# A transformer's first feed-forward with seven block products for eight, and conditioning sums spread over later stages

## What was changed

The first feed-forward uses the same code as the second: three groups with seven block products, then one direct group. Two activation slots and the sums move into the buffer of the residual X, which is stored to DRAM and loaded again around each feed-forward. The conditioning pieces of these 28 become 512 wide and 4 row blocks deep ("half sums", two per piece, 28 in all). Their loads are issued mostly by GpSimd; they are spread: 20 half sums in the first feed-forward, four in the second mixer's output product, four in the second feed-forward.

```diff
+        ada_half = [at("ada_half", "AD", [P, 4, 512]), at("ada_half_x", "X", [P, 4, 512])]
+        acc_ring = [at("ada_acc_c", "C", [P, 512])[:], at("ada_acc_s", "S2", [P, 512])[:], acc[:].rearrange("p a b -> p (a b)")]
+        def ada_buffer(n):
+
+            return ada_half[n % 2 if 10 <= n < 20 else 0]
...
@@ sync: around the groups, for both feed-forwards
+                    if g == 0:
+                        sp.wait_ge(sem("xs_ready"), NC * (BOUNDS[came_from] + 1))
+                        sp.dma_start(x_dram, X[:].rearrange("p c d -> p (c d)")).then_inc(sem("x_out"), 16)
...
+                sp.wait_ge(sem("f_product"), fast_made(st, FAST - 1, 6, 1))
+                if st == 0:
+                    sp.wait_ge(sem("ada_summed"), 40)
+                sp.dma_start(X[:].rearrange("p c d -> p (c d)"), x_dram).then_inc(sem("x_in"), 16)
...
@@ tensor: both feed-forwards
+                first_pair(came_from, t0, q0)
+                for g in range(FAST):
+                    for j in range(0 if g else 2, 4):
+                        fast_up(st, g, j)
+                        if st == 0 and g and j >= 2:
+                            (ada_rows4 if j == 2 else ada_turn4)(g - 1)
+                        if st == 1 and (g, j) == (2, 3):
+                            ada_rows4(6)
+                    for m in range(7):
+                        fast_product(st, g, m)
+                        if st == 1 and (g, m) == (2, 2):
+                            ada_turn4(6)
...
@@ scalar, direct group of the first feed-forward
+                    if st == 0 and j < 5:
+                        act.wait_ge(sem("ada_summed"), 30 + 2 * j)
+                        act.dma_start(ada_buffer(11 + 2 * j)[:], ada_cols(11 + 2 * j)).then_inc(sem("ada_in"), 16)
...
@@ scalar, second mixer's output product
+                if i < 4:
+                    act.wait_ge(sem("ada_summed"), 40 + i)
+                    act.dma_start(ada_half[0][:], ada_cols(20 + i)).then_inc(sem("ada_in"), 16)
...
@@ vector
+            def ada_half_sum(n):
+
+                unit, half = n // 2, n % 2
+                o = acc_ring[unit % 3]
...
+                w = ada_buffer(n)
+                for k in range(4):
+                    which = c_act[:, 4 * half + k:4 * half + k + 1]
+                    if half == k == 0:
+                        i = dve.tensor_scalar(o, w[:, k], which, None, ALU.mult)
+                    else:
+                        dve.drain()
+                        i = dve.scalar_tensor_tensor(o, w[:, k], which, o, ALU.mult, ALU.add)
+                i.then_inc(sem("ada_summed"), 1)
...
+                for g in range(FAST):
+                    if st == 0 and g:
+                        ada_half_sum(4 * g - 2)
+                    fast_lo(st, g, 2)
+                    if st == 0:
+                        ada_half_sum(4 * g - 1 if g else 0)
+                    if st == 1 and g:
+                        ada_half_sum(22 + 2 * g)
+                    fast_lo(st, g, 3)
+                    if st == 0:
+                        ada_half_sum(4 * g if g else 1)
+                    if st == 1 and g:
+                        ada_half_sum(23 + 2 * g)
+                    if st == 0 and g:
+                        ada_half_sum(4 * g + 1)
+                    fast_lo(st, g, 4)
+                    fast_sum(st, g, "B11", "B12")
...
@@ gpsimd
+            def ada_load(n):
+
+                pool.wait_ge(sem("ada_summed"), 20 + n - (1 if 11 <= n < 20 else 0))
+                pool.dma_start(ada_buffer(n)[:], ada_cols(n)).then_inc(sem("ada_late"), 16)
...
+                for g in range(FAST):
+                    if st == 0:
+                        for n in range(4 * g - 1 if g else 0, 4 * g + 2):
+                            ada_load(n)
+                    elif g:
+                        for n in (22 + 2 * g, 23 + 2 * g):
+                            ada_load(n)
+                    fast_acc(st, g)
+                    if st == 0:
+                        ada_load(4 * g + 2)
```

More of the change, by code:

```diff
@@ L94 @@
 FAST_IN, loads = {}, [2] * 3
-for g, buffers in enumerate(FAST_RAW):
+for g, buffers in enumerate(2 * FAST_RAW):
     for name, r in zip(FAST_NAMES, buffers):
-        if (g, name) not in ((0, "u0"), (0, "u1")):
+        if g % FAST or name not in ("u0", "u1"):
             loads[r] += 1
@@ L104, in fast_raw, with fast_low, fast_block, fast_summed @@
     return FAST_RAW[g][FAST_NAMES.index(name)]
[L107 to L124, removed]
+def fast_low(st, g, i):
+    return 31 * st + 11 * g + i - 1
+def fast_block(st, g, b):
+    return 20 * st + 8 * g - 4 + b + 1
+def fast_summed(st, g, name):
+    return 24 * st + 8 * g + FAST_SUMS.index(name) + 1
+def fast_added(st, g, m, c):
+    return 38 * st + 12 * g + 2 * m + c + 1 - (2 if m == 6 and g < FAST - 1 else 0)
+def fast_made(st, g, m, c):
+    return 42 * st + 14 * g + 2 * m + c + 1
 ADA_HEAD = 8
@@ L509, in t5_rows, with fast_in @@
                 sp.dma_start(t5_dram[:, rows], bandm[:].unsqueeze(1).broadcast_to([WH, 8, 512])).then_inc(sem("t5_out"), 16)
[L511 to L531, removed]
+            def fast_in(st, g, name, src):
+                which = FAST_IN[FAST * st + g, name][0]
+                sp.dma_start(f_raw[fast_raw(g, name)][:].rearrange("p (k n) -> p k n", n=src.shape[2]), src).then_inc(sem(which), 16)
@@ L565, in _ @@
                     tile_in(j % 2, r3(j % 2), cols(w2[:, g, :], j * 256, 256), T0["b_out"] + 4 * g + j)
-                gy_write(2 + g)
+                if g == 0:
+                    gy_write(2)
             sp.wait_ge(sem("sgu_y"), NSGU)
             gy_read(2)
[L569 to L617, removed]
@@ L1168, in _ @@
             last_pair("a_out", t0 + 2, q0 + 1, "U", g_hi, g_lo)
-            def ffn(name, first, ada):
-                t0, q0 = T0[name], N0[name] // 4
[L1173 to L1195, removed]
-                group(0, after=first)
-                with pe.Fori(1, 3) as g:
-                    group(g)
-                group(3, last=True)
-                last_pair(name, t0 + 30, q0 + 15, "U", g_hi, g_lo)
@@ L1201, in _, with fast_up @@
-            ffn("ffn0", "a_out", True)
+            def fast_up(st, g, j):
+                pe.wait_ge(sem("f_lo"), fast_low(st, g, j))
+                wh, wl = (w.rearrange("p (k n) -> p k n", k=KB) for w in fast_slot(11 * g + j))
+                for b in range(2):
+                    m, bs = 2 * (j % 2) + b, slice(b * P, b * P + P)
+                    if j == 0:
+                        pe.wait_ge(sem("f_added"), fast_added(st, g - 1, 6, b))
+                    elif j == 1:
+                        pe.wait_ge(sem("f_added"), fast_added(st, g - 1, 3, b))
+                    else:
+                        pe.wait_ge(sem("f_g"), 24 * st + 8 * g + m + 1)
+                    for k in range(KB):
+                        for i, (x, y) in enumerate([(wh, h_hi), (wh, h_lo), (wl, h_hi)]):
+                            mm = pe.matmul(bank[m][:], x[:, k, bs], y[:, k], start=(k == i == 0), stop=(k == KB - 1 and i == 2))
+                    mm.then_inc(sem("f_up"), 1)
@@ new lines, in fast_product @@
+            def fast_product(st, g, m):
+                pe.wait_ge(sem("f_lo"), fast_low(st, g, 4 + m))
+                pe.wait_ge(sem("f_a_lo"), 24 * st + 8 * g + FAST_A_LO[m])
+                wh, wl = (w.rearrange("p (k n) -> p k n", k=4) for w in fast_slot(11 * g + 4 + m))
+                ah, al = fast_a_slot(g, m)
+                begins = m < 2 or (m == 5 and g == 0)
+                for c in range(2):
+                    if m < 2:
+                        pe.wait_ge(sem("f_g"), 24 * st + 8 * g + 4 + 2 * m + c + 1)
+                    elif m != 5:
+                        pe.wait_ge(sem("f_added"), fast_added(st, g, m - 2, c))
+                    o, cs = bank[6 + c if m == 5 else 2 * (m % 2) + c], slice(c * P, c * P + P)
+                    for k in range(4):
+                        for i, (x, y) in enumerate([(ah, wh), (ah, wl), (al, wh)]):
+                            mm = pe.matmul(o[:], x[:, k, cs], y[:, k], start=(k == i == 0 and begins), stop=(k == 3 and i == 2),
+                                           skip_group_check=True)
+                    mm.then_inc(sem("f_product"), 1)
@@ new lines, in ffn, with turned @@
+            def ffn(st, name, came_from):
+                t0, q0 = T0[name], N0[name] // 4
+                first_pair(came_from, t0, q0)
[10 more added lines that the diff above has]
+                            ada_turn4(6)
+                for j in range(4):
+                    tile(t0 + 2 + j, j % 2, q0 + 1 + j // 2, h_hi, h_lo, parts=slot("WU"[j // 2], j % 2),
+                         added=fast_added(st, FAST - 1, 6, 0) if j == 0 else None)
+                    if st == 0 and j == 1:
+                        ada_rows4(2)
+                    if st == 0 and j == 2:
+                        ada_turn4(2)
+                    if st == 0 and j == 3:
+                        ada_rows4(3)
```

(201 more changed lines are left out.)

553 lines of the change are left out of this document (209 added, 344 removed).

## What the kernel has to compute

```python
def first_block(x, c, ...):
    c_act = jax.nn.silu(c)
    for i in range(2):
        mod = c_act @ ada_w[i] + ada_b[i]                 # ada_w[i]: 1024 x 6144
        sh1, sc1, g1, sh2, sc2, g2 = jnp.split(mod[:, None, :], 6, axis=-1)
        h = rmsnorm(x, norm_g[i, 0]) * (1.0 + sc1) + sh1
        y = mlstm_mixer(h, ...) if i == 0 else sgu_mixer(h, ...)
        x = x + g1 * rmsnorm(y, norm_g[i, 1])
        h = rmsnorm(x, norm_g[i, 2]) * (1.0 + sc2) + sh2
        y = jnp.square(jax.nn.relu(h @ ffn_w1[i])) @ ffn_w2[i]   # 1024 -> 4096 -> 1024
        x = x + g2 * rmsnorm(y, norm_g[i, 3])
    return x
```

## Where the time went without the edit

| | |
|---|---|
| time, median of 3 runs | 2060.5 us (2056.84 to 2061.21) |
| profiled execution | 2058.68 us, of it span 2056.9 us |
| PE busy | 2019.9 us, 98% |
| PE weight load busy | 1686.5 us, 82% |
| VectorE (DVE) busy | 1223.0 us, 59% |
| ScalarE (ACT) busy | 882.6 us, 43% |
| GpSimd (POOL) busy | 114.4 us, 6% |
| granted TensorE clock | 0.996 of full |
| DMA | 251.52 MB, mean 122 GB/s |

### Profiler output for the unedited kernel

The page is one execution under the profiler, slowest core; times in us unless marked ns, Lnnn a source line. Parts: engine busy times, 40 slices in busy tenths (PEclk is TensorE's granted clock), DMA queues, the critical chain, the costliest instruction groups (busy, mean ns, idle before and its releaser), DMA issues.

```text
span 2056.9 us, 27536 instructions
## 1 busy us (share of the span) xinstructions
PE 2019.9 (98%) x10822; PEld 1686.5 (82%) x10822; DVE 1223.0 (59%) x1805; ACT 882.6 (43%) x1300; POOL 114.4 (6%) x103
## 2 busy tenths in 40 slices
PE   6999999999999999999999999999999999999998
PEld 4898888888887888988888888876777798888887
DVE  4668857666566345655674735345579736545455
ACT  3333473424247222346454446245455545324233
POOL 0000010000001015100000001000211000000000
PEclk9999999999999999999999999999999999999999
DMA  9562337666553523333434332310132133323321
GB/s 317 164 237 92 116 109 234 196 220 202 184 174 102 164 82 103 96 73 109 161 81 127 123 98 92 121 62 11 57 105 86 42 113 103 103 82 103 103 72 72
DMA packets 225821, 251.52 MB, mean 122 GB/s; under 512 B 11026, under 2 KB 211117, under 8 KB 224805
## 3 DMA queue, kind: packets, MB, share of 16 engines
q1 hardware_dynamic: 181824, 202.45, 31.1%
q10 hardware_dynamic: 42293, 44.27, 6.6%
q0 software_dynamic: 1584, 3.15, 0.9%
HBM read 240.77 MB, written 8.42 MB: 121 GB/s over the span
## 4 chain that ended last, share of the span: by engine, by line
PE 93%; DVE 3%; DMA 1%; ACT 1%; issue 1%; DVEq 1%; SPq 0%; ACTq 0%; POOL 0%; POOLq 0%
PE bank L728 31%; PE bank L800 26%; PE bank L1282 6%; PE bank L1264 5%; PE bank L902 4%; PE bank L1414 4%; PE bank L831 2%; PE bank L972 2%; PE bank L1386 1%; PE bank L1397 1%; PE bank L1116 1%; PE bank L1361 1%; PE bank L1470 1%; PE bank L1455 1%; PE bank L1364 1%; PE bank L1237 1%
## 5 line engine op out<-in xcount | busy, mean ns | idle before, releaser
L728 PE MATMUL bank<-h_hi,w_both_hi 128*128 128x512 f32 x464 | 182.4, 393 | 0.0
L728 PE MATMUL bank<-h_lo,w_both_hi 128*128 128x512 f32 x464 | 181.2, 391 | 0.0
L728 PE MATMUL bank<-h_hi,w_both_lo 128*128 128x512 f32 x464 | 181.1, 390 | 0.0
L2259 DVE TENSOR_TENSOR w_both_lo<-raw,w_both_hi 128x2048 fp32r<-128x2048 f32 x52 | 119.1, 2290 | 68.0 <-ACT w_both_hi L1540 68.0
L2259 DVE TENSOR_TENSOR u_both_lo<-raw,u_both_hi 128x2048 fp32r<-128x2048 f32 x50 | 114.2, 2290 | 76.2 <-ACT u_both_hi L1540 76.2
L1540 ACT ACTIVATE u_both_hi<-raw 128x2048 fp32r<-128x2048 f32 x50 | 94.8, 1907 | 122.4 <-PE bank L800 77.4
L728 PE MATMUL bank<-h_hi,u_both_hi 128*128 128x512 f32 x368 | 143.5, 390 | 0.0
L728 PE MATMUL bank<-h_hi,u_both_lo 128*128 128x512 f32 x368 | 143.2, 389 | 0.0
L728 PE MATMUL bank<-h_lo,u_both_hi 128*128 128x512 f32 x368 | 143.2, 389 | 0.0
L1540 ACT ACTIVATE w_both_hi<-raw 128x2048 fp32r<-128x2048 f32 x50 | 94.8, 1907 | 95.8 <-PE bank L800 44.1
L800 PE MATMUL bank<-u_both_hi,g_hi 128*128 128x512 f32 x312 | 123.5, 396 | 0.0
(11 more groups left out here) (504 smaller groups left out, 5089.8 us busy)
## 6 DMA issues: line engine op xcount, KB each, us to landing
raw<-in_ffn_w SPq DMA_DIRECT2D x64, 1024.0 KB, 5.3
ada_raw<-in_ada_w ACTq DMA_DIRECT2D x40, 1024.0 KB, 5.2
raw<-in_w_up SPq DMA_DIRECT2D x22, 1024.0 KB, 5.1
raw<-in_b_w_in SPq DMA_DIRECT2D x16, 1024.0 KB, 5.4
raw<-in_w_in SPq DMA_DIRECT2D x15, 1024.0 KB, 5.5
raw<-in_a_w_in SPq DMA_DIRECT2D x12, 1024.0 KB, 6.2
ada_head<-in_ada_w SPq DMA_DIRECT2D x8, 1024.0 KB, 12.2
raw<-in_b_w_out SPq DMA_DIRECT2D x8, 1024.0 KB, 7.2
```

Of the source, the lines that this page charges most:

```text
L728: mm = pe.matmul(o, x, y, start=(k == 0 and j == 0), stop=(k == kc - 1 and j == 2))
L2259: dve.tensor_tensor(lo, raw[s][:], f32(hi), ALU.subtract).then_inc(sem("split_done"), 1)
```

## Expected

TensorE was taken to bound the kernel where the change acts. From 2060.5 us, less 16.3 saved, plus 10 of stalls and 1 for other waits, it forecast 2055 us, range 2044 to 2067; faster 0.54, within 0.2% 0.24, slower 0.22.

## Measured

Run time went up by 1.3%.

The changed kernel took 2086.09 us (median of 4 runs, 2082.35 to 2089.68); the kernel before, in runs beside it, 2058.88 us (2056.84 to 2061.21). The ratio is 1.0132, 95% interval 1.0109 to 1.0154: 27 us slower. (The profiled execution was the fastest of the four.) 2055 us was forecast, with a range to 2067.

What follows compares the result with a forecast made beforehand.

Steps and rivals of the forecast that it cites:

- The saving of 16.3 us of TensorE: First feed-forward, three groups: seven block products (38.08 us) instead of eight (43.52 us) save 16.3 us, all on the path.
- The waits in groups 1 and 2: First feed-forward: VectorE's sums and three single-buffer loads stall TensorE some 5 us in each of two groups, 10 in all.
- VectorE's difference of weight quarters: Groups 1 and 2, first feed-forward: forecast to end at about +40 us, against a latest end of about +35 us without stall.
- I add 1 us for the other waits: Allowance of 1 us for all waits besides the 10 us of stalls in groups 1 and 2 of the first feed-forward.
- a way to the other side: Loads take 9 us, stalls 8 to 11 us per group, more in second mixer's output product: about 2067 us; slower 0.22.
- they only move: The conditioning's row products on TensorE: they stay as many and only move; no cost was given for moving them.
- GpSimd's loads in the groups: First feed-forward's groups: a plain GpSimd load beside the weight loads estimated at 6.5 to 8 us; three loads counted 7 each.
- The sums' own time: VectorE: 0.7 us a pass, 2.8 us a half sum; 11 us of sums counted in groups 1 and 2, first feed-forward.
- The second feed-forward: Its groups take two sums and one load wait each, inside the idle time, so no cost was added.

## Afterwards

### Why the prediction was wrong

**The main cause.** The change made VectorE wait, in its program order, for conditioning loads of 1 MB that are issued only once the half sum before has released their buffer, between the weight splits on which TensorE lives. With all 28 loads left out and every sum kept, the kernel took 2051.3 us against 2086.1: 34.8 us, more than the 27.2 us that the change lost. Leaving the loads out also takes 28 MB of traffic away, but in the groups VectorE's long waits are for these loads themselves (14.8 us in group 1) and not for weights.

**The saving of 16.3 us of TensorE was right.** Seven block products (168 matmuls, 38.08 us) replace eight (192, 43.52 us) in three groups. With the loads and all but 14 of the 112 half-sum passes left out, the seven-product form kept its code, its own sums and its weight and residual traffic and took 2042.3 us against 2057.8 before, 15.5 us less; from the start of the first feed-forward to the second mixer it was 14.5 us shorter. The form itself did not fail.

**The waits in groups 1 and 2 were right in kind, and the 10 us forecast for them came out by luck.** VectorE's difference of weight quarters was forecast to end at +40 us in the group and ended at +39.5 us in group 1, but its parts were off and cancelled: the three waits for loads make 14.8 us and not 21, since a split runs beside each load (the loads took 5.4 to 8.0 us, 6.2 in the mean, against 6.5 to 8 estimated), while splits, sums of quarters and half sums took some 24 us and not 18. The stop of TensorE was forecast at 5 us each and measured 2.9 and 3.3 us; in three other profiles with the same groups the first of these was 1.4 to 1.7 us. What the sum left out was group 0, which stopped for 4.0 us: its first half sum waits 2.8 us for a load that GpSimd issues only after the last piece of h, the feed-forward's input (289.1 us), its second 3.7 us for the next load. The three stops make 10.2 us, the number forecast for two.

**The clock was left out of the sum.** Behind the 4.0 us stop TensorE ran at granted clock 0.50 (1.2 GHz), 9 matmuls in 3.7 us, and was back at 1.00 within 8 us of going on; behind the 2.9 us stop it stayed at 1.00, and behind one of 1.9 us it was 0.51 for the next 3.5 us. Over the stretch from the first feed-forward to the end of the second, slow matmuls cost about 9 us more than before. With the ten loads of the groups left out the kernel took 2065.7 us, 20.4 us less, though the three stops measure 10.2 us. The profiled executions differ by 16.8 us, and their stretches say where: the groups were 14.7 us shorter (the stops and some 4 us of slow matmuls), the direct group behind them 3.8 us (its stop fell from 4.2 to 2.3 us and the clock stayed at 1.00), the stretches of the two later stops 2.3 us together; other stretches were 4.0 us longer. The Trainium skill, "TensorE: Matmul & The Clock Gate", Part 1: The HAM clock gate, says that the throttled state is the default and that activity releases it. This trace agrees as far as it goes: 0.50 behind the 4.0 us stop, 1.00 again while TensorE went on.

**The failing step is "I add 1 us for the other waits".** Outside the groups the profiled execution had five more, 23.9 us together:

- 13.1 us in the second mixer's output product, on a weight split that stands behind a half sum in VectorE's program. VectorE stood for 10.8 us at that half sum, whose load landed after 14.9 us. With the four loads of that product left out: 2070.7 us, 15.4 us less. The forecast had this place only as a way to the other side.
- 4.2 and 1.0 us in the direct group, where TensorE stood at the row products of the conditioning and at turning them into columns. The load into the second buffer is issued by ScalarE after the last block product and took 21.4 us.
- 3.7 us at the boundary. SyncE issues loads in order, and the residual's reload waits for the twentieth half sum; the next mixer's first weights stood behind it. With one weight load put ahead, the wait was 0.9 us and the kernel took 2079.4 us, 6.7 us less, of which 4.1 us lie at this place.
- 1.9 us in the stage behind it, where TensorE, about to turn a conditioning row into columns, waits for ScalarE's copy of it, which stands in ScalarE's program behind work that waits for VectorE. This stop is as long with all loads and nearly all sums left out, and the kernel before had none there, which leaves the moved row products, of which the forecast said that "they only move"; no run put them back.

With the saving (-16.3), the stops in the groups (10.2), these 23.9 us and about 9 us of slow matmuls the sum gives about +27 us. From the start of the first feed-forward to the end of the second the profiled execution was 29.9 us longer, outside them 6.2 us shorter; what made it shorter there was not tested.

**Two conditioning loads, of 14.9 and 21.4 us, were slow for a reason that the rows forecast from do not show.** They were in flight beside a store of 4 KB in 1,024 pieces of 4 bytes, which took 12.9 and 14.4 us. With the same store in 128 pieces of 32 bytes, it took 5.2 us in the second mixer, the two loads 6.3 and 8.6 us instead of 14.9 and 21.4, and the kernel 2066.3 us, 19.8 us less (of which 4.6 us in the profiled executions lie ahead of both stores, so some 15 us belong to them). The kernel before had such a store at the same place ahead of the output product and two weight loads beside it that landed after 11.6 and 12.3 us, and TensorE did not wait: nothing in VectorE's order hung on it. The forecast priced GpSimd's loads in the groups at about 7 us, worked out from medians, and put no price on a slow single load. The Trainium skill, "DMA: Bandwidth & Descriptors", Queues, rings and completion order, says that each DMA engine takes turns between its queues packet by packet. That a store in SyncE's queue slows a load in ScalarE's agrees with it in kind; no run here separates queue from engine.

**The sums' own time** was taken as hidden outside the groups. Leaving out 98 of 112 passes, with no loads in either kernel, gave 9.0 us (2051.3 to 2042.3). The groups had no waits without loads, so this lies elsewhere: 2.8 us around the boundary, where the last half sum gates SyncE, and 4.6 us in the output product and just behind it, where a sum of 2.9 us stands between two splits.

**The second feed-forward was right.** Two half sums and one load wait per group fitted into idle time: 312.0 us before, 313.3 after, and 313.2 with the loads and nearly all sums left out.

### What to carry to other kernels

When TensorE is 98% busy, price a saving in matmuls against every wait that the new order puts into the engines that feed it, and add the matmuls at the lower clock behind the stops (about 9 us for 34 us of stops here). A side task with one buffer costs load latency plus work each time it stands in the feeding engine's program, and the latency to use is the slowest load in that stretch: look for small-piece stores and for queues whose next load stands behind a gate.

### What the runs showed of the hardware that was not expected

- Beside a 4 KB store in 4-byte pieces two 1 MB loads of other buffers moved at under 60 GB/s for some 10 us; they landed after 13.3 us (SyncE's) and 14.9 us (ScalarE's), and after 5.0 and 6.3 us when the pieces were 32 bytes.
- The length of a stop did not decide alone whether the clock fell. Stops of 3.7, 4.0, 4.2 and 13.1 us were followed by a granted clock of 0.50, and so was one of 1.9 us (0.51 over the next 3.5 us); the one of 2.9 us in group 1 was not. The stop of 3.3 us in group 2 was followed by 0.78 over the next 7.8 us. In the kernel before the clock was 0.51 over 3.5 us at 1311 us with no stop ahead, behind 24 matmuls of one column.
- A plain 1 MB load issued by GpSimd landed after 5.6 us in the median (5.4 to 13.3), like ScalarE's 5.3; the accumulating one stayed at 8.6.
